# Order of the identity matmuls in a chunked RWKV-7 state chain

**Trace summary.** The page is one execution under the profiler, slowest core; times in us unless marked ns, Lnnn a source line. Parts: engine busy times, 40 slices in busy tenths (PEclk is TensorE's granted clock), DMA queues, the critical chain, the costliest instruction groups (busy, mean ns, idle before and its releaser), DMA issues.

```text
span 582.5 us, 13044 instructions; the slowest of 8 cores (579.1 to 582.5 us)
## 1 busy us (share of the span) xinstructions
PE 488.3 (84%) x5650; PEld 389.0 (67%) x5650; DVE 280.9 (48%) x603; ACT 209.7 (36%) x431; POOL 83.1 (14%) x160
## 2 busy tenths in 40 slices
PE   0579899999999998946886678777786899999995
PEld 0145556656655666945775457666676999999995
DVE  2465423738839749772276344344433444443003
ACT  4431147247256265300522672222233344443001
POOL 2000000103815806882000000000000000000000
PEclk9989999999999999967677596799999899999998
DMA  8999460552362333511000258200069999999801
GB/s 250 335 345 309 164 206 16 201 184 71 112 219 81 123 126 109 185 37 8 5 3 3 56 96 273 74 3 3 3 127 314 296 340 339 311 308 290 310 1 38
DMA packets 39368, 91.35 MB, mean 157 GB/s; under 512 B 17728, under 2 KB 19008, under 8 KB 38672
## 3 DMA queue, kind: packets, MB, share of 16 engines
q1 hardware_dynamic: 29680, 86.00, 45.9%
q10 hardware_dynamic: 8832, 2.23, 2.3%
q0 software_dynamic: 800, 2.29, 1.3%
HBM read 84.19 MB, written 6.33 MB: 155 GB/s over the span
## 4 chain that ended last, share of the span: by engine, by line
PE 71%; DVE 12%; ACT 7%; issue 4%; DMA 3%; SPq 2%; ACTq 0%; DVEq 0%
PE ps L567 19%; PE ps L974 14%; PE ps L984 7%; PE ps L670 4%; PE ps L499 3%; DMA ada_first<-ada 3%; DVE SAV L1682 3%; PE ps L583 3%; PE ps L641 2%; PE ps L923 2%; PE ps L847 2%; PE ps L840 2%; SPq L468 2%; PE ps L855 1%; DVE TE L1500 1%
## 5 line engine op out<-in xcount | busy, mean ns | idle before, releaser
L567 PE MATMUL ps<-XS,raw 128*128 128x342 f32 x432 | 133.2, 458 | 2.4 <-ACT XS L1036 2.4
L567 PEld LDWEIGHTS ps<-XS,raw 128*128 128x128 f32 x432 | 80.8, 192 | 46.9 <-issue 9.2
L974 PE MATMUL ps<-HX,raw_late 128*128 128x132 f32 x400 | 45.5, 276 | 0.0
L974 PEld LDWEIGHTS ps<-HX,raw_late 128*128 128x128 f32 x400 | 45.2, 190 | 0.0
L670 PE MATMUL ps<-XS,raw 128*128 128x134 f32 (+1 forms) x176 | 32.6, 354 | 4.8 <-issue 2.4
L415 POOL TENSOR_TENSOR dtmp<-DA 128x14 f32<-128x14 f32 (+6 forms) x56 | 35.5, 634 | 4.4
L1749 DVE SCALAR_TENSOR_TENSOR Z<-UALL,par,Z 128x132 f32<-128x132 f32 x44 | 15.6, 356 | 39.8 <-ACT Z L1264 39.8
L670 PEld LDWEIGHTS ps<-XS,raw 128*128 128x128 f32 x176 | 29.4, 239 | 6.5 <-issue 5.1
L1263 ACT ACTIVATE UALL<-ps 128x132 f32<-128x132 f32 x44 | 12.4, 282 | 49.9 <-PE ps L974 49.9
L417 POOL TENSOR_TENSOR DA<-DA,dtmp 128x14 f32<-128x14 f32 (+6 forms) x56 | 24.0, 429 | 4.4
L984 PE MATMUL ps<-GX,raw_late 128*128 128x132 f32 x208 | 23.8, 276 | 0.8 <-ACT Z L1264 0.8
(11 more groups left out here) (302 smaller groups left out, 885.3 us busy)
## 6 DMA issues: line engine op xcount, KB each, us to landing
raw_late<-up SPq DMA_DIRECT2D x25, 512.0 KB, 12.5
raw<-w_in SPq DMA_DIRECT2D x20, 512.0 KB, 4.1
raw_own<-ada SPq DMA_DIRECT2D x19, 512.0 KB, 6.1
ada_first<-ada SPq DMA_DIRECT2D x16, 512.0 KB, 18.3
raw<-ada SPq DMA_DIRECT2D x13, 512.0 KB, 5.7
raw_late<-down SPq DMA_DIRECT2D x13, 512.0 KB, 5.8
raw_early<-up SPq DMA_DIRECT2D x11, 512.0 KB, 14.3
XS<-xT SPq DMA_DIRECT2D x4, 1026.0 KB, 11.0
```

The source lines that it names most:

```text
L567: mm = nc.tensor.matmul(ps[:, b + t, 0:SL], raw_slot(m)[:, k * P:(k + 1) * P], XS[:, k, SLICES[t]], start=(k == 0), stop=(k == KD - 1))
L974: mm = nc.tensor.matmul(ps[:, i % 8, 0:NF], raw_slot(m)[:, k * P:(k + 1) * P], HX[:, k], start=(k == 0), stop=(k == KD - 1))
```

**Starting point.**

| | us |
|---|---|
| median of the timed runs | 589.93 (588.58 to 608.26) |
| profiled execution's own time | 584.27 |
| its span, the slowest core | 582.5 |
| TensorE busy | 488.3 (84%) |
| VectorE busy | 280.9 (48%) |
| ScalarE busy | 209.7 (36%) |
| identity matmuls L847, first and last start | 355.8 and 420.1 |

**Reference program.**

```python
def step(S, inp):
    r_t, w_t, k_t, v_t, kk_t, a_t = inp
    sa = jnp.einsum('bhvk,bhk->bhv', S, -kk_t)
    S = (S * w_t[:, :, None, :] + sa[..., None] * (kk_t * a_t)[:, :, None, :]
         + v_t[..., None] * k_t[:, :, None, :])
    return S, jnp.einsum('bhvk,bhk->bhv', S, r_t)
S_T, o = lax.scan(step, S0, xs)
```

**Change tried.** In each chunk the matmuls that bring the state into PSUM are issued group by group: those of group 0 behind the right side of group 0, and those of group 1 behind the solve of group 0. Before, those of both groups stood together behind both right sides and ahead of both solves. The number of matmuls, their operands and every wait stay as they are.

```diff
             for c in range(NCH):
-                for part in (chain_rhs, chain_before, chain_sa, chain_state):
-                    for g in range(2):
-                        part(c, g)
+                chain_rhs(c, 0)
+                chain_before(c, 0)
+                chain_rhs(c, 1)
+                chain_sa(c, 0)
+                chain_before(c, 1)
+                chain_sa(c, 1)
+                for g in range(2):
+                    chain_state(c, g)
```

**Estimate beforehand.** The prediction took the TensorE-VectorE loop through 16 chunks as the bound; savings of 4.4 + 0.7 + 0.4 = 5.5 us, reaching the end nearly whole, take 588.6 and 589.9 us to 584.0 us, range 580.5 to 587.5.

**After the run.** The edit saved 1.4% of the run time.

In the first comparison the changed kernel took 581.2 us (581.53 and 580.85) and the kernel before 589.5 us (588.58, 589.48 and 589.93): a ratio of 0.9862, interval 0.9831 to 0.9892, or about 8 us. In a second one, with more runs of both (7 of the changed kernel and 13 of the kernel before), the ratio was 0.9936, interval 0.9900 to 0.9971: 3.8 us by the point and 1.7 to 5.9 us by the interval. Figures of executions in which a die was slowed are left out of the ratios; with them the median of the changed kernel in the first comparison is 595.02 us and says nothing of the change.

The account below looks back on a forecast made before the run.

Parts of the forecast that it names:

- this loop: Chain of 16 chunks: TensorE waits for VectorE's decayed states and VectorE for TensorE; a chunk takes 3.54 us.
- the second half: Eight identity matmuls between the two solves: claimed free, as the second solve ends before VectorE finishes the first group's decay.
- The price of the turn back to 128 rows: Between the right sides: eight 64-row matmuls and the return take 0.33 us, making the second right side 0.09 us late.
- The first chunk: Start of the chain, without a wait between its right sides: claimed to give about 0.4 us.
- the twelve with a wait between the right sides: Chunks of the chain claimed to save 0.46 - 0.09 = 0.37 us each, 4.4 us in the sum.
- 4.4 + 0.7 + 0.4 = 5.5 us: Whole saving in the chain: 4.4 from 12 chunks, 0.7 from the last three, 0.4 from the first.
- the last three: Last chunks, where state reads fill TensorE between the right sides: only the second half saved, 0.23 us each.
- The way to a slower time: TensorE's granted clock lower for more of the chain, as the work pattern changed: 600 us; slower by over 2%: 0.03.
- The price of about 1 us a chunk at the lower level: In the chain, what a chunk would take more at TensorE's lower granted clock, giving 600 us.

**Why the prediction was right, and which of its steps were wrong.**

**The main cause.** The 16 records of identity matmuls held TensorE for 0.46 us a chunk between the second right side and the first solve, on the loop that sets the chain's pace. The change took both groups of eight out of that place. A chunk went from 3.54 to 3.21 us, the chain of 16 chunks from 66.4 to 62.3 us (medians over the cores of each trace), and the rest of the kernel kept its length: 354.2 and 354.5 us ahead of the chain, 159.1 us behind it in both, so what the chain saved reached the end, as forecast. With the identity matmuls left out altogether a chunk took 3.08 us, which is the 0.46 us whole.

**That the bound is this loop: right.** VectorE's decay waits for TensorE and TensorE for the decay. With only group 1 of the identity matmuls moved behind the first solve, the chunk fell by 0.23 us to 3.31; with only group 0 moved between the right sides, by 0.09 to 3.45. The two add up to 0.32, and together they measured 0.33.

**That the second half costs nothing: right, by a nearer wait than the one that it named.** The prediction let the eight matmuls between the two solves cost nothing because the second solve would end before VectorE had finished the first group's decay. With group 1 alone moved, the full 0.23 us of its eight matmuls came out as gain. But the first matmul of the state's change stands behind the second solve in TensorE's order, and VectorE's decay waits for it, so a delay there would have reached the decay. There was room because TensorE waited at that place for the copy of the first solve's result. Before the change:

```profile
392.37 0.69 PE L855 MATMUL ps<-SAV,BKT 128*64 128x64 f32 x16 [0.26 <-DVE SAV L1675]
```

After it TensorE goes on without that wait. From the first solve to the state's change it is 0.94 us with the eight matmuls between the solves (387.30 to 388.24), and 0.94 us with no identity matmuls at all (381.55 to 382.49).

**The price of the turn back to 128 rows: right in kind, sized too small.** The prediction let the second right side come 0.09 us late, since eight 64-row records and the return to 128-row matmuls took 0.33 us. It read that from state reads that stream 4 columns. The identity matmuls stream 64, and between the two right sides they take 0.38 us (386.54 to 386.92 in the trace after): the right sides are 0.76 us apart instead of 0.62, a delay of 0.14. The trace before already held the right row: in its next-to-last chunk the state reads stream 64 columns, and from the second group's reads at 413.50 us to its right side at 413.88 us it is 0.38:

```profile
413.50 0.45 PE L830 MATMUL ps<-Eo,SAV 64*64 64x64 f32 x8
413.88 0.45 PE L840 MATMUL ps<-SAV,AM 128*64 128x64 f32 x8
```

So a chunk saved 0.33 and not 0.37.

Next to a block of the same shape the eight records hold TensorE for only 0.24 us (387.58 to 387.82, between two solves); the other 0.14 is the change of shape. The Trainium skill says under "TensorEngine Tiling (Array Packing)", Key Properties, that changing the tiling mode drains TensorE, while moving to another tile of the same mode does not. The trace agrees: 0.24 us without a change, 0.38 with one.

**The first chunk: wrong.** Because nothing waits between its right sides, it was to give 0.4 us. It lost 0.26: from the first state read to the first matmul of the state's change it took 6.13 us before and 6.39 after on cores with the same clock. There nothing waits between the right sides, because all initial states are ready, and TensorE's granted clock was at its lower level (0.50, the 1.2 GHz level, from 355.0 to 359.8 us on core 5 before the change). So there is no idle time to fill: the same blocks run in another order, with four changes of shape where there were two. The timeline of core 0 after the change, at the same lower clock:

```profile
356.90 0.69 PE L840 MATMUL ps<-SAV,AM 128*64 128x64 f32 x8
357.52 0.69 PE L847 MATMUL ps<-SAV,cst 64*64 64x64 f32 x8
358.14 0.69 PE L840 MATMUL ps<-SAV,AM 128*64 128x64 f32 x8
358.77 0.69 PE L879 MATMUL ps<-RH,UW 64*64 64x64 f32 x8
359.25 0.64 PE L847 MATMUL ps<-SAV,cst 64*64 64x64 f32 x8
359.68 0.64 PE L879 MATMUL ps<-RH,UW 64*64 64x64 f32 x8
360.24 1.48 PE L855 MATMUL ps<-SAV,BKT 128*64 128x64 f32 x32
```

and of core 0 before:

```profile
356.64 1.12 PE L840 MATMUL ps<-SAV,AM 128*64 128x64 f32 x16
357.69 1.12 PE L847 MATMUL ps<-SAV,cst 64*64 64x64 f32 x16
358.60 1.06 PE L879 MATMUL ps<-RH,UW 64*64 64x64 f32 x16
359.72 1.59 PE L855 MATMUL ps<-SAV,BKT 128*64 128x64 f32 x32
```

From the first right side to the first matmul on the state it is 3.34 us after and 3.08 before. The first solve does come earlier by 0.09 us (1.87 against 1.96), but the state's change stands behind the second solve in TensorE's order. With group 1 alone moved, which adds no change of shape, this stretch is 362.79 - 359.84 = 2.95 us, and shorter than before; so it is group 0's place that costs. The size fits: at this clock eight records hold TensorE for 0.62 us where the shape changes behind them (357.52 to 358.14) and for 0.43 where it does not (359.25 to 359.68), 0.19 us a change. Two more changes are 0.38 us by that, and with group 0 alone moved the stretch from the first state read grew by 0.40; with group 1 alone it shrank by 0.13.

**The second chunk** was counted among the twelve with a wait between the right sides, and it has none. Before the change, on core 0, both stood in one piece:

```profile
361.57 0.67 PE L840 MATMUL ps<-SAV,AM 128*64 128x64 f32 x16
```

From there to the next chunk's it took 3.14 us before and 3.22 after, so this chunk lost 0.08 where 0.37 was forecast. On the other cores with its clock it took 3.17 to 3.27 us before, so on none did it gain more than 0.05. From the first chunk's state change to its start core 0 got 0.13 back (1.85 us before, 1.72 after); the others had taken 1.59 to 1.69 there before and got nothing.

**The sum.** Forecast 4.4 + 0.7 + 0.4 = 5.5 us. On core 0 of both traces, which had no pause: 3.6 us from eleven chunks at 0.33, 0.7 from the last three (0.24, 0.23 and 0.23, as forecast, because there the state reads fill the gap between the right sides), and from the first state change to the start of the third chunk 0.05 (0.13 less 0.08), less 0.26 ahead of that: 4.1 us. So 1.4 us of the forecast 5.5 were not there: about 0.4 in the eleven chunks, 0.45 in the second and 0.5 in the first.

The forecast time was 584 us; the first comparison measured 581.2 us, 8 us below the kernel before. Only 4.1 us of that are in the traces; with more runs of both the difference was 3.8 us (0.9936, 0.9900 to 0.9971). The other 4 us are not explained. In the second comparison the changed kernel took 579.48 to 587.11 us and the kernel before 585.97 to 590.20 us, and the five times of the first comparison lie inside these bands, so scatter between executions may be all of it. The forecast's difference of 5.5 us stands between the two measured ones, and its range of 580.5 to 587.5 us holds the 581.2 us as well as the 585.7 us that 3.8 us off 589.5 would give: that the time came out right says little for the terms, of which two, the 4.4 and the 0.4, were too large.

**The way to a slower time** was a lower clock over more of the chain. On four cores of one execution of the changed kernel the granted clock was 0.81 over most of it and a chunk took 3.45 us, still less than the 3.54 of before at the full clock. The same 0.81 stood in the kernel without identity matmuls and in neither half of the change alone, nor in the first two traces; no run shows that the new order brings it. The price of about 1 us a chunk at the lower level came from no row. With group 0 alone moved, one core had a granted clock of 0.50 over two chunks, and they took 4.86 us each where 3.45 was usual: 1.41 us more.

**What to carry to other kernels.**

In a chain that two engines pass to and fro, matmuls that depend on nothing new should stand where TensorE waits. Here 0.23 us a chunk came from the place between the two solves, ahead of a wait for the copy of the first one's result: it was free, since the neighbours have the same shape. Only 0.10 came from the place between the right sides, because small matmuls between others of another tile shape add two changes of shape, and the 0.38 us that they hold TensorE did not fit the 0.24 us that were left there (0.62 - 0.38). Price such a block by a row with the same shape, the same number of columns and the same neighbours, and look for stretches, such as the first chunk, where the gap that is to be filled doesn't exist.

**What the hardware showed beside this.**

TensorE pauses in the fourth chunk, on some cores of an execution and not on others, with nothing in the profile that it waits for. The longest was in the trace of the kernel before, on core 5:

```profile
368.26 0.45 PE L840 MATMUL ps<-SAV,AM 128*64 128x64 f32 x8 [0.45 <-DVE SAV L1682]
...
371.10 0.69 PE L840 MATMUL ps<-SAV,AM 128*64 128x64 f32 x8 [2.39 <-issue]
```

Behind it the granted clock was at the lower of its two levels from 370.8 to 377.3 us (0.50), so that the chain took 70.3 us on this core where 66.3 was usual. The pause stood on cores 2 and 5 before (and 0.12 us of one on core 4), on cores 1, 2 and 7 after (0.29, 1.24 and 0.57 us), and in the same chunk on one or two cores, five in all, of the three later executions that kept all the work. It stands there with the change and without it. Its cause was not tried in a run, but the traces point at one. In all eleven of these pauses TensorE goes on 1.3 to 1.6 us after the end of a 16 KB transfer of the DMA queue that the profile names as instruction (on core 5 above the transfer ran from 368.56 to 369.62 us). On the cores without a pause the same matmul came as late behind that transfer or later, with one exception (1.1 us). So TensorE may have waited there for its next instructions.

The granted clock of 0.81 was steady: 0.81 in every stretch of 5 us from 365 to 395 us on core 0 of one execution of the changed kernel, and its chunks took 3.45 to 3.46 us each time. The Trainium skill, under "TensorE: Matmul & The Clock Gate", Part 1, tells of such a state beside the half and the full rate: a peak-current limit takes the whole die to 13 of 16 pulses, 81.2%. The level agrees with the 0.81 measured. The extent differs in this execution, where cores 0, 1, 4 and 5, two of each die, had it while the other four were at 1.00; in the kernel without identity matmuls it was cores 0 to 3, one whole die.
